# Expert weights in 2 MB chunks in a ring of nine places, with six chunks and a half expert more loaded ahead of the routing, fp32 scatter and rows in chunk order

## The chip, the cores and the metric

The kernel runs on one NeuronCore of a Trainium2 chip. The metric is device time in microseconds (us) of one execution. A program's runs come with one profiled execution, and its trace is what is read here.

## The reference

One layer of a hybrid encoder block for 256 tokens of width 1024, in fp32. First comes the front: an RMSNorm, one input projection, differential attention on one half of the columns and a Hyena long convolution (by FFT) on the other, an output projection and a residual. Then the mixture of experts, which is most of the time:

```python
logits = tok @ router_w + router_b              # 256 tokens, 32 experts
top_logit, top_e = lax.top_k(logits, 4); top_w = softmax(top_logit)
# for every expert e and its tokens xb
g = min(xb @ w_gate[e] + b_gate[e], 7); u = clip(xb @ w_up[e] + b_up[e], -7, 7)
a = (u + 1.0) * (g * sigmoid(1.702 * g))
y = a @ w_down[e] + b_down[e]                   # summed over a token's 4 experts by top_w
```

The tail adds a gated per-layer embedding (`sigmoid(h @ w_ple_gate + b) * rms_norm(p @ w_ple)`) and a last RMSNorm. Each expert has three matrices of 1024 x 1024 fp32, 12 MB in all. With these inputs the router gives tokens to 31 of the 32 experts (none to expert 14); experts 0, 3, 8, 10 and 27 have between 65 and 128 tokens, the others at most 64.

## The kernel before

It is written in Bass: five instruction streams, one per engine, ordered by semaphores alone. The order on each engine is the order of the code.

**Front.** SP (SyncE) issues every DMA. It loads the input projection's six groups of 2 MB into `ring` (lines 284 to 297), then, as projections finish, the first eight 1 MB chunks of expert 0 (L303), `w_out` (L306), the biases (L314, L315) and, after the output projection (`s["mix"]`), the last four chunks (L319). POOL (GpSimd) makes the spectrum products `Yre`, `Yim` (L373, L374), scales the router weights (L377) and splits the gate and up biases into three bf16 parts, the chain of L392 and L396; later it splits the normed tokens (L406). DVE (VectorE) scales the attention output (L1169) and the Hyena output (L1175, L1177, L1183) into `mixT`, and writes the normed tokens (`token_tile`, L1187). PE (TensorE) runs the output projection (L802), the Hyena norm sums (L796), the routing sums (L844 to L871), the first gather (L885) and `open_sums` (L877).

**Blocks.** Tokens of an expert are handled in blocks of 64 slots, so that 31 experts give 36 blocks. PE's loop body, one pass per block:

- biases (L936), then gate and up: eight chunks, each 256 rows of a matrix, four matmuls a chunk (`gate_up`, L915). Two matmuls run beside each other in the two column halves of the array, since a block has 64 slots;
- `scatter()` of the block before (L895, L897): its output rows, split into three bf16 parts, added to the sums of all tokens in four PSUM banks, eight matmuls;
- slot weights and the selection matrix of this block (L957, L959), the gather of the next block in two parts (L885, 18 and 30 matmuls) and between them the turn of the activations `act` (L966);
- down: four chunks (L979).

DVE works out `act` between gate/up and the turn: L1315, L1316, L1318, L1321. ACT (ScalarE) takes the sigmoid (L566), copies the turned activations (L571), scales the output rows (L576) and starts their split (L580), which DVE ends (L1329 to L1337).

**Weights.** The ring has 12 places of 1 MB, and four more in `wother`. SP's loop (L327 to L343) goes over the experts in order; the first four chunks of an expert go to `ring` and `wother` by turns and wait for nothing, the others wait until the same chunk of the expert before has been used in its last block (`s["used"]`, L342). So at most 16 chunks are held. The loop starts when the table of the routing is written and `open_sums` is done (L324 to L326). Rows of a chunk are dealt as `(p j) n -> p j n` with `j=2`, 8 KB in one piece for each partition; for that, tokens and activations are read by PE with a step of two (L885, L966).

**Tail.** `w_ple`, `p` and four chunks of `w_ple_gate` follow in places that the last expert frees (L346 to L354). PE: `ple(0)`, `ple(1)` (L985), the last scatter, `ple(2)`, `ple(3)`, the turn of `h` (L1003), the gate (L1016, 32 matmuls).

## Time and profile before

| | us |
|---|---|
| median of three runs | 1260.54 |
| lowest and highest | 1251.37 and 1262.45 |
| the profiled execution | 1262.02 |
| its span, first to last instruction | 1260.1 |

The span is what the rows below are measured in; 1.9 us of the execution lie around it. A time in a row counts from the span's start. A busy share says what an engine did, not what it was waited for: the chain of waits tells that.

### The profile page before, as it was taken

To read this page: it belongs to the slowest core of one execution; us is meant where nothing else is said; L and a number is where in the kernel's file an instruction comes from. 1 tells how busy PE (TensorE), PEld (TensorE's weight loads), DVE (VectorE), ACT (ScalarE), POOL (GpSimd) and SP (SyncE) were. 2 spreads that over 40 slices of the span, in tenths; PEclk is the share of its full clock that TensorE was granted. 3 is DMA by queue.
4 is the path that set the end of the run, shared out by engine and by line. 5 is a ranking of instruction groups with operands and counts; after the bars stand their busy time and mean duration, and the time that the engine had idled before them with its cause. 6 is when DMAs were issued, how large, how long until landed. Compare 5 with 4: busy or idle time off the path is not lost.

```text
span 1260.1 us, 18919 instructions
## 1 busy us (share of the span) xinstructions
PE 1187.2 (94%) x6784; PEld 513.4 (41%) x6821; DVE 375.3 (30%) x848; ACT 268.6 (21%) x465; POOL 34.0 (3%) x21
## 2 busy tenths in 40 slices
PE   6999887999999999999999998999999999999997
PEld 5677544333433334333343333333333333333343
DVE  2434664223223222232222232222222222232324
ACT  3123302111212112121121211111111211221143
POOL 0010152000000000000000000000000000000000
PEclk9999995999999999999999999999999999999988
DMA  9830404389959999794999999999999999799940
GB/s 353 303 134 1 179 1 167 134 332 423 422 203 422 422 422 423 302 424 200 383 422 421 422 421 423 422 422 421 423 421 422 421 422 422 300 423 422 421 192 33
DMA packets 67412, 420.49 MB, mean 334 GB/s; under 512 B 7943, under 2 KB 9256, under 8 KB 19784
## 3 DMA queue, kind: packets, MB, share of 16 engines
q1 hardware_dynamic: 67400, 420.32, 81.5%
q8 instruction: 8, 0.13, 0.0%
q14 instruction: 4, 0.03, 0.0%
HBM read 419.25 MB, written 1.05 MB: 334 GB/s over the span
## 4 chain that ended last, share of the span: by engine, by line
PE 68%; DMA 24%; DVE 4%; issue 1%; SPq 1%; ACT 1%; POOL 0%; DVEq 0%; ACTq 0%
PE bank L915 29%; DMA ring<-in_w_gate 21%; PE bank L979 14%; PE bank L642 5%; PE bank L885 3%; PE bank L897 3%; PE bank L1016 2%; DMA ring<-in_w_up 2%; PE bank L895 2%; PE bank L802 1%; PE bank L636 1%; PE bank L966 1%; SPq L343 1%; PE bank L957 1%; PE bank L936 1%
## 5 line engine op out<-in xcount | busy, mean ns | idle before, releaser
L915 PE MATMUL bank<-ring,shared 128*64 128x512 f32 x1792 | 403.1, 598 | 24.7 <-DMA ring<-in_w_up 12.9
L979 PE MATMUL bank<-ring,shared 128*64 128x512 f32 x1152 | 255.1, 595 | 0.0
L915 PEld LDWEIGHTS bank<-ring,shared 128*64 128x64 f32 x1792 | 125.0, 137 | 289.9 <-issue 216.2
L1329 DVE TENSOR_TENSOR shared<-shared 64x512 f32<-64x512 f32 x36 | 24.6, 684 | 416.0 <-ACT rw L580 416.0
L979 PEld LDWEIGHTS bank<-ring,shared 128*64 128x64 f32 x1152 | 79.5, 137 | 145.7 <-issue 143.9
L566 ACT ACTIVATE shared<-shared 128x512 f32<-128x512 f32 x36 | 22.7, 629 | 459.7 <-DVE shared L1315 459.7
L1315 DVE TENSOR_SCALAR shared<-bank 128x512 f32<-128x512 f32 x36 | 24.9, 692 | 311.3 <-PE bank L915 311.3
L915 PE MATMUL bank<-shared 128*64 128x512 f32 x512 | 113.7, 593 | 0.8 <-DMA shared<-in_w_up 0.5
L576 ACT ACTIVATE shared<-bank,shared 128x512 f32<-128x512 f32 x36 | 24.7, 687 | 236.9 <-PE bank L979 236.9
L642 PE MATMUL bank<-shared,ring 128*128 128x256 f32 x320 | 73.4, 389 | 1.0 <-DVE shared L1052 1.0
L897 PE MATMUL bank<-rt,shared 64*128 64x512 bf16 x144 | 56.3, 391 | 11.4 <-issue 8.9
L642 PEld LDWEIGHTS bank<-shared,ring 128*128 128x128 f32 x320 | 61.4, 194 | 13.5 <-issue 3.8
L885 PE MATMUL bank<-shared 128*128 128x64 bf16 x1776 | 64.8, 194 | 0.2 <-DVE shared L1288 0.2
L915 PEld LDWEIGHTS bank<-shared 128*64 128x64 f32 x512 | 36.3, 136 | 69.1 <-issue 59.7
L885 PEld LDWEIGHTS bank<-shared 128*128 128x128 bf16 x1776 | 61.6, 99 | 0.8 <-DVE shared L1288 0.4
L566 ACT ACT_TABLE_LOAD x36 | 46.2, 1283 | 1.3 <-issue 0.7
L802 PE MATMUL bank<-ring,shared 128*128 128x512 f32 x64 | 30.0, 622 | 2.8 <-DVE shared L1183 2.8
L895 PE MATMUL bank<-rw,shared 128*128 128x512 bf16 x72 | 28.5, 396 | 0.0
L1016 PE MATMUL bank<-ring,shared 128*128 128x512 f32 x64 | 27.7, 593 | 0.0
L568 ACT CAST shared<-bank 128x256 bf16<-128x256 f32 x36 | 13.4, 372 | 65.6 <-PE bank L959 65.6
L897 PEld LDWEIGHTS bank<-rt,shared 64*128 64x128 bf16 x144 | 13.4, 93 | 33.3 <-issue 33.3
L966 PE MATMUL bank<-cols,shared 128*128 128x128 f32 x144 | 26.0, 303 | 0.7 <-DVE shared L1321 0.7
(249 smaller groups left out, 875.5 us busy)
## 6 DMA issues: line engine op xcount, KB each, us to landing
ring<-in_w_down SPq DMA_DIRECT2D x124, 1024.0 KB, 15.9
ring<-in_w_gate SPq DMA_DIRECT2D x94, 1024.0 KB, 17.7
ring<-in_w_up SPq DMA_DIRECT2D x94, 1024.0 KB, 18.8
shared<-in_w_gate SPq DMA_DIRECT2D x30, 1024.0 KB, 19.3
shared<-in_w_up SPq DMA_DIRECT2D x30, 1024.0 KB, 21.4
ring<-in_w_in SPq DMA_DIRECT2D x6, 2048.0 KB, 14.7
ring<-in_w_out SPq DMA_DIRECT2D x1, 4096.0 KB, 12.8
ring<-in_w_ple_gate SPq DMA_DIRECT2D x4, 1024.0 KB, 17.0
```

What stands on the lines that cost most here:

```text
L566: sc.activation(sg, g, ACT.Sigmoid, scale=ALPHA).then_inc(s["sg"], 1)
L576: sc.activation(y, ps[7][:], ACT.Copy, scale=slot_w).then_inc(s["yhi"], CHUNKS // 2)
L642: m = pe.matmul(half(6 + b, c), win[grp][:, k, at:at + P], aT[:, k], start=k == 0, stop=k == KD - 1)
L802: m = pe.matmul(ps[(0, 2, 6, 7)[n]][:], mixT[:, k, P * (n // 2):P * (n // 2) + P], wout[:, k, 512 * (n % 2):512 * (n % 2) + 512], start=k ...
L885: m = pe.matmul(ps[6][:, SLOTS * k:SLOTS * k + SLOTS], tok3[n][:, i, 256 * (k // 2) + k % 2:256 * (k // 2) + 256:2], sel[:, i], start=i + ...
L895: pe.matmul(ps[2 * i + hh][:], selT[:, P * i:P * i + P], y_big[hh], start=False, stop=False, skip_group_check=True)
L897: m = pe.matmul(ps[2 * i + hh][:], selT[r, P * i:P * i + P], y_last[r, :], start=False, stop=False, skip_group_check=True)
L915: m = pe.matmul(ps[bk][64 * hh:64 * hh + 64, :], xg[:, SLOTS * k:SLOTS * k + SLOTS], w[:, j, 512 * hh:512 * hh + 512], start=False, stop=k ...
L966: m = pe.transpose(ps[5][:, P * j:P * j + P], act[:, 256 * (j // 2) + j % 2:256 * (j // 2) + 256:2], ident)
L979: m = pe.matmul(ps[7][64 * hh:64 * hh + 64, :], actT[:, at:at + SLOTS], wslot[8 + c][:, j, 512 * hh:512 * hh + 512], start=k == 0, stop=k ...
L1016: m = pe.matmul(ps[n][:], hT[:, k, P * i:P * i + P], wslot[TWICE + k // 2][:, k % 2, 512 * hh:512 * hh + 512], start=k == 0, stop=k == KD - 1)
L1315: dve.tensor_scalar(g, ps[4][:], LIMIT, None, ALU.min).then_inc(s["g"], 1)
```

## The change

**Ring.** Nine places of 2 MB, 18 MB in all. A chunk is now 512 rows of a matrix, an expert is six chunks (gate, up, gate, up, down, down), and 16 KB of a partition are one piece (`j=4`). An expert takes two thirds of the ring; `turn`, its rank among the experts used modulo three, says which. SP issues an expert's first three chunks when the expert two before has freed its last three, and the other three when the expert before has freed its first three. It also waits until the same chunk of the expert before has landed. The work buffers of the front move into the ring's places (`inside`) and into a smaller `work`.

**Ahead of the routing.** `w_out` is loaded earlier, all six chunks of expert 0 and three of expert 1 are loaded in the front; expert 1 is always counted as used. The bias loads come earlier in SP's order and POOL's split of them also waits for `s["pv"]` (the last attention product), since it writes where `v` lay.

**Block.** Output rows are no longer split: ACT copies them once, and the scatter is four fp32 matmuls of 64 rows with slot weights in the selection matrix. That matrix is two fp32 turns (`selw`). `token_tile` and the last step of `act` write their results four ways dealt (rows' order), and PE reads them in one piece. PE picks the ring places by three comparisons of `turn` ahead of gate/up and three ahead of down. A table for SP (`expert_table`) is made by four more small matmuls behind `open_sums`.

In PE's stream, between gate/up and down (banks are PSUM; `s_a` is `act` written, `s_aTe` its turned copy, `s_sTs` the selection matrix copied), before:

```order
L897 MATMUL bank<-rt,shared 128x512
L950 UNCONDITIONAL_BRANCH
L954 REGISTER_ALU
L957 MATMUL bank<-cols,shared 128x1 [waits s_g,s_sel]
L957 MATMUL bank<-cols,shared 128x1
L959 MATMUL bank<-shared 128x128 x2
L885 MATMUL bank<-shared 128x64 x18
L966 MATMUL bank<-cols,shared 128x128 [waits s_a]
L966 MATMUL bank<-cols,shared 128x128 x3
L885 MATMUL bank<-shared 128x64 x30
L971 ISA
L979 MATMUL bank<-ring,shared 64x512 [waits d_w8,s_aTe,s_sTs]
```

The first row is the last of eight scatter matmuls. The same place of PE's stream now, from the last three of four scatter matmuls (L900; L965 turns `selw`, L890 gathers, L972 turns `act`, L935 is down):

```order
L900 MATMUL bank<-work 128x512 x3
L958 UNCONDITIONAL_BRANCH
L962 REGISTER_ALU
L965 MATMUL bank<-cols,work 128x128 [waits s_g,s_sel]
L965 MATMUL bank<-cols,work 128x128
L890 MATMUL bank<-small,work 128x64 x18
L972 MATMUL bank<-cols,work 128x128 [waits s_a]
L972 MATMUL bank<-cols,work 128x128 x3
L890 MATMUL bank<-small,work 128x64 x30
L979 COMPARE_AND_BRANCH [waits s_aTe,s_sTs]
L981 REGISTER_ALU
L935 MATMUL bank<-ring,work 64x512 [waits d_w4]
```

Four matmuls are gone from the scatter and two from the selection; the wait for the turned activations has moved from the first down matmul to a comparison ahead of it.

In SP's stream, from the load of `g_ffn` to the last load ahead of the loop over experts, before:

```order
L308 DMA shared<-in_g_ffn 128x1024 [waits s_u]
L310 DMA shared<-in_b_down 32x1024 [waits s_pr]
L314 DMA shared<-in_b_gate 32x1024 [waits s_yi]
L315 DMA shared<-in_b_up 32x1024
L314 DMA shared<-in_b_gate 32x1024
L315 DMA shared<-in_b_up 32x1024
L314 DMA shared<-in_b_gate 32x1024
L315 DMA shared<-in_b_up 32x1024
L319 DMA ring<-in_w_down 128x2048 [waits s_mix]
L319 DMA ring<-in_w_down 128x2048 x3
L320 DMA shared<-in_b_ple_gate 128x1024
L321 DMA shared<-in_g_final 128x1024
```

And the same stretch now, up to SP's first read of the table:

```order
L309 DMA work<-in_g_ffn 128x1024 [waits s_pr]
L296 DMA ring<-in_w_down 128x4096 [waits s_u,s_yi]
L296 DMA ring<-in_w_down 128x4096
L315 DMA work<-in_b_down 32x1024 [waits s_prep]
L316 DMA work<-in_g_final 128x1024
L296 DMA ring<-in_w_gate 128x4096 [waits d_w0,s_mix]
L296 DMA ring<-in_w_up 128x4096 [waits d_w1]
L296 DMA ring<-in_w_gate 128x4096 [waits d_w2]
L322 DMA work<-in_b_ple_gate 128x1024 [waits s_opened]
L323 DMA work<-in_g_ple 128x1024
L327 TENSOR_LOAD table [waits s_tabr]
```

Expert 0's down chunks have moved ahead of `mix`, three chunks of expert 1 stand in their place, and the bias loads have gone ahead of this stretch.

The core of the diff:

```diff
-CHUNKS = 12
-TWICE = 4
+CHUNKS = 6
+AHEAD_OF_ROUTE = 2
+THIRDS = ((0, 1), (2, 0), (1, 2))
+PLACES = (2, 3, 4, 5, 6, 7, 8, 0, 1)
...
-        ring = sb("ring", [P, 12, 2048])
+        ring = sb("ring", [P, 9, SLOT])
...
-            return w[0, ex, 256 * c:256 * c + 256].rearrange("(p j) n -> p j n", j=2)
+            return w[0, ex, 512 * c:512 * c + 512].rearrange("(p j) n -> p j n", j=4)
...
+        def slot_of(turn, c):
+            return PLACES[3 * THIRDS[turn][c // 3] + c % 3]
...
+            sp.wait_ge(s["proj"], 4)
             sp.dma_start(wout, a["w_out"][0].rearrange("(k p) n -> p k n", p=P)).then_inc(d_wout, 16)
+            for c in range(4):
+                sp.wait_ge(s["proj"], 6 + 2 * c)
+                load_first(0, c)
+            sp.wait_ge(s["sc"], 4)
             for n in range(PARTS):
...
+            load_first(0, 4)
+            load_first(0, 5)
...
             sp.wait_ge(s["mix"], 4)
+            for c in range(3):
+                sp.wait_ge(d_w[c], 16)
+                load_first(1, c)
...
+                    for t in range(3):
+                        with sp.If(turn_ == t):
+                            for c, (w, half_) in enumerate(CH):
+                                sp.wait_ge(s["used"], earlier + (c + 4) if c < 3 else before + (c - 2))
+                                sp.wait_ge(d_w[c], landed)
+                                sp.dma_start(wslot[slot_of(t, c)], next_expert_rows(a[w], ex, half_)).then_inc(d_w[c], 16)
...
             pool.wait_ge(d_bias, 16 * 2 * PARTS)
+            pool.wait_ge(s["pv"], 4)
...
-                            sc.activation(y, ps[7][:], ACT.Copy, scale=slot_w).then_inc(s["yhi"], CHUNKS // 2)
-                            sc.wait_ge(s["yhi"], b * CHUNKS + CHUNKS // 2)
-                            for hh in range(2):
-                                r = slice(64 * hh, 64 * hh + 64)
-                                sc.copy(y_big[hh][r, :], y[r, :]).then_inc(s["yhi"], CHUNKS // 4)
+                            sc.copy(y, ps[7][:]).then_inc(s["ye"], CHUNKS)
...
                         r = slice(64 * hh, 64 * hh + 64)
-                        pe.matmul(ps[2 * i + hh][:], selT[:, P * i:P * i + P], y_big[hh],
-                                  start=False, stop=False, skip_group_check=True)
-                        m = pe.matmul(ps[2 * i + hh][:], selT[r, P * i:P * i + P], y_last[r, :],
+                        m = pe.matmul(ps[2 * i + hh][:], selT[r, P * i:P * i + P], y[r, :],
                                       start=False, stop=False, skip_group_check=True)
...
             for n in range(4):
                 open_sums(n)
+            expert_table()
...
+                            for t in range(3):
+                                with pe.If(turn_ == t):
+                                    for c in range(4, CHUNKS):
+                                        pe.wait_ge(d_w[c], loaded + 16)
+                                        down(c, wslot[slot_of(t, c)])
...
-                            dve.tensor_tensor(act, u, sg, ALU.mult).then_inc(s["a"], 1)
+                            dve.tensor_tensor(act.rearrange("p (j q) -> p q j", j=4), u.rearrange("p (q j) -> p q j", j=4),
+                                              sg.rearrange("p (q j) -> p q j", j=4), ALU.mult).then_inc(s["a"], 1)
```

The split of the output rows on DVE (L1329 to L1337) is removed whole. In the tail, the gate waits for both halves of the turned `h`, and its weights come in two loads of 2 MB.

## Rows read from the trace of the kernel before

**Rows 1.** The page: rate in 40 slices of the span; the instruction queues (packets, MB, share).

```profile
GB/s 353 303 134 1 179 1 167 134 332 423 422 203 422 422 422 423 302 424 200 383 422 421 422 421 423 422 422 421 423 421 422 421 422 422 300 423 422 421 192 33
q8 instruction: 8, 0.13, 0.0%
q14 instruction: 4, 0.03, 0.0%
```

**Rows 2.** Stretches: length, busy PE, PEld, DVE, ACT, POOL, clock, DMA share, GB/s.

```profile
24.00:42.00 18.00, 18.00 (x78) 13.96 (x77) 6.89 (x19) 1.89 (x4) 0.00 (x0) 1.00 1.06 369
582.00:598.00 16.00, 16.00 (x80) 5.50 (x78) 4.39 (x12) 3.37 (x5) 0.00 (x0) 1.00 0.00 1
598.00:1060.00 462.00, 432.66 (x2655) 161.75 (x2666) 115.61 (x272) 87.01 (x144) 0.00 (x0) 1.00 1.01 419
880.00:910.00 30.00, 27.39 (x169) 9.91 (x166) 7.23 (x17) 5.44 (x9) 0.00 (x0) 1.00 1.01 422
```

**Rows 3.** The chain of waits, one block: start us, us, what.

```profile
634.30 7.02 PE bank L979 x32
...
641.75 13.73 PE bank L915 x64
...
658.05 0.54 PE bank L957 x4
658.58 0.13 PE bank L959 x2
...
659.24 0.56 PE bank L966 x4
...
660.67 1.43 PE bank L979 x5
```

**Rows 4.** Timeline of that block: DVE's first and last step to `act`.

```profile
655.53 0.69 DVE L1315 TENSOR_SCALAR shared<-bank 128x512 f32<-128x512 f32 x1 [7.17 <-PE bank L915]
...
657.58 0.69 DVE L1321 TENSOR_TENSOR shared<-shared 128x512 f32<-128x512 f32 x1
```

**Rows 5.** The chain of waits, whole span.

```profile
73.10 1.06 PE bank L667 x8
74.16 1.71 PE bank L659 x4
...
216.96 0.99 PE bank L936 x3
...
1060.21 1.94 PE bank L915 x8
...
1199.22 7.04 PE bank L979 x32
...
1215.92 5.42 PE bank L985 x8
...
1223.17 27.64 PE bank L1016 x64
```

**Rows 6.** SP's timeline: DMA issues.

```profile
597.76 0.33 SPq L343 DMA_DIRECT2D ring<-in_w_gate  x1
...
641.35 0.33 SPq L343 DMA_DIRECT2D ring<-in_w_down  x1
644.71 0.34 SPq L339 DMA_DIRECT2D shared<-in_w_gate  x1
```

**Rows 7.** Timeline of DVE and POOL in the front.

```profile
144.28 0.88 DVE L1169 SCALAR_TENSOR_TENSOR shared<-shared,small 128x256 f32<-128x256 f32 x2
...
157.19 1.89 POOL L392 CAST shared<-shared 96x2048 bf16<-96x2048 f32 x1 [13.70 <-DMA shared<-in_b_up]
159.15 4.06 POOL L396 TENSOR_TENSOR shared<-shared 64x2048 f32<-64x2048 f32 x1
160.33 5.19 DVE L1183 SCALAR_TENSOR_TENSOR shared<-shared,cols 128x256 f32<-128x256 f32 x2
```

**Rows 8.** The page, DMA issues: KB each, median us to landing.

```profile
shared<-in_b_gate SPq DMA_DIRECT2D x3, 128.0 KB, 2.7
```

More of the change, by code:

```diff
@@ new lines, in build @@
+        wslot = [ring[:, c].rearrange("p (j n) -> p j n", j=4) for c in range(9)]
+        win = [ring[:, n].rearrange("p (k n) -> p k n", k=KD) for n in range(6)]
+        wout = ring[:, 0:2].rearrange("p a n -> p (a n)").rearrange("p (k n) -> p k n", k=KD)
+        prod = place(0, 2048).rearrange("p (n c) -> p n c", n=4)
+        xn = place(2048, 2048).rearrange("p (i d) -> p i d", i=TI)
+        E = place(4096, 2048).rearrange("p (s c i k) -> p s c i k", s=2, c=2, i=TI)
+        diffT = place(6144, 1024).rearrange("p (s j q) -> p s j q", s=2, j=TI)
@@ L177, in tiny @@
+        g, u, sg, act = (place(at, 512) for at in (7168, 7680, 8192, 8704))
+        bple, gfin = place(2048, D), place(3072, D)
+        hT = place(4096, 2048).rearrange("p (k t) -> p k t", k=KD)
+        e = [place(6144, D), place(9216, D)]
+        final = place(7168, 2048).rearrange("p (i d) -> p i d", i=TI)
+        squares = place(7168, D)
+        gple = place(10240, D)
         def tiny(at, n, p=P):
@@ L345, in _ @@
[L345 to L354 removed]
+            sp.dma_start(gple, a["g_ple"][0:1, :].to_broadcast([P, D])).then_inc(d_gains, 16)
@@ new lines, in _ @@
+            sp.wait_ge(s["tabr"], 4)
+            before = sp.value_load(table[0:1, TE:TE + 1], min_val=0, max_val=CHUNKS * NB)
+            for c in range(3, CHUNKS):
+                sp.wait_ge(s["used"], before + (c - 2))
+                sp.wait_ge(d_w[c], 16)
+                load_first(1, c)
+            with sp.Fori(0, NE - AHEAD_OF_ROUTE) as ex:
+                before = sp.value_load(table[0:1, bass.ds(ex + (TE + 1), 1)], min_val=0, max_val=CHUNKS * NB)
+                after = sp.value_load(table[0:1, bass.ds(ex + (TE + 2), 1)], min_val=0, max_val=CHUNKS * NB)
+                with sp.If(before + 1 <= after):
+                    landed = sp.value_load(table[0:1, bass.ds(ex + (TL + 2), 1)], min_val=32, max_val=16 * NX)
+                    turn_ = sp.value_load(table[0:1, bass.ds(ex + (TS + 2), 1)], min_val=0, max_val=2)
+                    earlier = sp.value_load(table[0:1, bass.ds(ex + (TF + 2), 1)], min_val=0, max_val=CHUNKS * NB)
+                    for t in range(3):
[4 more added lines that the diff above has]
+                                sp.dma_start(wslot[slot_of(t, c)], next_expert_rows(a[w], ex, half_)).then_inc(d_w[c], 16)
+                    sp.wait_ge(d_w[0], 16)
@@ L917, in gate_up, with down @@
                 m.then_inc(s["used"], 1)
-            pe.wait_ge(s["tabr"], 3)
+            def down(c, w):
+                for j in range(4):
+                    at = P * j + SLOTS * (c - 4)
+                    for hh in range(2):
+                        m = pe.matmul(ps[7][64 * hh:64 * hh + 64, :], actT[:, at:at + SLOTS], w[:, j, 512 * hh:512 * hh + 512],
+                                      start=c == 4 and j == 0, stop=c == 5 and j == 3)
+                m.then_inc(s["used"], 1)
+            pe.wait_ge(s["tabr"], 2)
             blocks = pe.value_load(table[0:1, TE + NE - 1:TE + NE], min_val=0, max_val=CHUNKS * NB)
@@ L956, in _ @@
                             for i in range(TI):
-                                pe.matmul(ps[4][:, S:S + 1], selw[:, i], ones[:, 0:1], start=i == 0, stop=i == 1)
-                            for i in range(TI):
-                                m = pe.matmul(ps[4][:, P * i:P * i + P], sel2[:, i], ident16, start=True, stop=True)
+                                m = pe.transpose(ps[4][:, P * i:P * i + P], selw[:, i], ident)
                             m.then_inc(s["sT"], 1)
```

418 lines of the change are left out of this document (185 added, 233 removed).

## The prediction

> **What bounds the kernel now.** I read the page's rate by slices first [rows 1], then stretches of it [rows 2], then the chain of waits [rows 3, 5], then the timelines of one block, of SP and of the front [rows 4, 6, 7]. The slices show a front of eight slices with little traffic, then a rate of 422 GB/s with holes. The holes are not the memory's: from 582 to 598 us nothing moves at all while PE is busy all the time [rows 2]. There the 16 places are full, because expert 10 has two blocks and frees nothing in its first. So the second half of the kernel has two limits by turns. Where PE is the limit, a block takes 660.67 - 634.30 = 26.37 us from down to down [rows 3]. Where the weights are, an expert of one block takes as long as its 12 MB, 12.58 MB / 422 GB/s = 29.83 us, or 2.486 us per 1 MB chunk [rows 2]; PE then waits. 31 experts cost the DMA 925 us and 36 blocks cost PE 949 us, so the two are nearly even, and the order of the experts decides. Up to expert 10 the two-block experts let the DMA run ahead and stop; from there to expert 27 all have one block, and the traffic is one unbroken stretch: it begins with the issue at 597.76 [rows 6] and ends when PE gets the last up chunk of expert 27 at 1060.21 [rows 5]. These are 16 experts without the four chunks already there and without the last four (down): 184 chunks, 184 x 2.486 = 457.4, and 5.05 us for the start, 462.45 in all. After it PE is the limit again, to the end of the last down at 1199.22 + 7.04 = 1206.26 [rows 5], 146.05 us.
>
> So the time is front, 14 blocks to the restart, that stretch, the rest, and the tail. I go through these five.
>
> **The front.** `expert_table` puts four matmuls behind `open_sums`, with a trip to DVE and back between the third and the fourth; I estimate 1.2 us. The bias split on POOL is the other edit. Before, its first step waited 13.7 us for the biases and began at 157.19; while its second ran (159.15 to 163.21), two L1183 on DVE took 5.19 us, where two L1169 of the same shape, with nothing on POOL, took 0.88 [rows 7]. DVE waits there until POOL's instruction ends. Now the bias loads stand ahead of `g_ffn` in SP's stream instead of behind `yi`, so they land before POOL is free, and the split starts 13.7 us earlier, near 143.5, right under the L1169 at 144.28. The four L1169 will end with the split, near 158, and the Hyena steps queued behind them on DVE come 8 us later; L1183 is then free of it and gains 6 us. What is lost is PE's order: the Hyena norm sums stand in its queue ahead of 12 matmuls of the output projection (two records each of 0.432 us, as L1016's 27.64 / 64 in rows 5, so 10.4 us), which ran during DVE's stall before and now wait for it. I take 2.5 us for that. `token_tile` in two steps adds 0.3. In all +4.0; the bounds are -2 (L1183's 6 us are won and nothing else is late) and +7.
>
> **A block on PE.** The eight bf16 scatter matmuls take from L915's end, 641.75 + 13.73 = 655.48, to 658.05: 2.57 us [rows 3]. The four fp32 ones of 64 rows alternate between the two row halves of the array. The scores (L667) do the same with 256 columns: eight records in 1.06 us, where eight in sequence would be 8 x 0.216 = 1.73; that is five steps of 0.213, each pair of halves overlapping. At 512 columns five steps are 2.13 us. If nothing overlapped it were 3.46, as L659, 64 rows in one half, needs over 0.42 per record [rows 5]; the L667 row is the nearer. So -0.4 (bounds -0.4 and +0.9). The selection goes from 0.54 + 0.13 to two fp32 turns at 0.14 (L966: 0.56 for four): -0.4. Reading `act` in one piece instead of with a step of two I put at 0.1 of the 0.56 (bounds 0 and 0.2). Against that stand two new costs. First, with 0.8 us less ahead of it, PE comes to the turn of `act` at 658.4, just as `act` is ready (657.58 + 0.69 = 658.27, rows 4), so that any slowing of that last step on DVE is paid in full. It now writes each element 512 bytes from the one before; no row has such a write. Below it is nothing, above I take a doubling, 0.69. No row leans to either end; I take 0.3, a little under the middle. Second, the wait for the turned `act` has moved onto a comparison, so one to three comparisons lie open between that wait and down. Below it is nothing; above, SP's whole step from one expert to the next, 644.71 - 641.35 = 3.36 us with some twenty instructions [rows 6]. Two comparisons of such instructions are a tenth of it, 0.3, less 0.05 that the gather still covers: 0.25, near the lower end. The block: 26.37 - 0.4 - 0.4 - 0.1 + 0.3 + 0.25 = 26.0, or 0.37 less, with bounds of 25.5 and, everything against it, 30.9. The comparisons ahead of gate/up cost nothing: PE's queue is filled by 7 us of down there. Without that lead they would cost the same 0.25 again.
>
> DVE's and ACT's split of the rows goes; in a block it was hidden behind 13.73 us of gate/up, so nothing is won there. The place of it is the tail.
>
> **The restart.** Before, SP's first issue waits until five chunks are used in expert 10's second block; now until one of 2 MB is. That is 3 x 13.73 / 8 = 5.15 us earlier in the block. So the restart is at 597.76 + 4.0 - 13 x 0.37 - 0.2 (the first block, with no scatter) - 5.15 = 591.6. The six chunks loaded ahead of the routing do not enter: at 582 to 598 the ring is full already, and it will be full at the same place again, however early the first experts came.
>
> **The stretch.** Of the 16 experts' 192 MB, three chunks of 2 MB are there and two are not needed, 192 - 6 - 4 = 182 MB, at the old rate 182 x 2.486 = 452.4 us. The pieces double from 8 to 16 KB. With pieces of 2 KB the rate was 369 [rows 2], or 89 ns for a piece on one of 16 engines, against 311 ns for 8 KB; a line through both has 37 ns per KB and 15 ns for each piece, and gives 606 ns for 16 KB, 29.1 us an expert. Below I set 29.1, above no change, 29.83; I take 29.4. So 445.9 + 5.05 = 451, and the last up chunk of expert 27 is there at 1042.5 (before: 1060.2). SP's added waits for landed chunks cost nothing here, since up to six chunks stay issued.
>
> **The rest and the tail.** The rest is 146.05 + 1.72 (a last chunk of 2 MB is worked off instead of 1 MB) - 6 x 0.37 = 145.5, so that down ends at 1188. Before, from there to the gate's start it took 1223.17 - 1206.26 = 16.9 us, in which PE waited for the split and ran `ple(2)`, `ple(3)` at 5.42 instead of 3.45 [rows 5]. Now 3.45 + 2.1 (scatter) + 3.45 + 3.0 (turn of `h` and its copies, both halves) = 12.0. The rest of the tail stays. The span then ends 53.9 - 4.9 = 49.0 after down, at 1237.0. With 1.9 us around it that is 1239 against the profiled 1262.0; that execution lay 1.5 above the median, so I predict 1237 against 1260.5.
>
> **The rivals.** *Jumps cost a fetch (slower).* The three copies of gate/up and of down lie one behind the other, and each block jumps over two of each. If a jump to code that is not at hand costs a fetch, the one ahead of down is open. The smallest loads landed in 2.7 us [rows 8]; at 2.7 a block, PE is the limit throughout: 221 + 36 x 28.7 = 1254 for the last down, and with 49.0 of tail and 0.4 around it a run of 1304. It turns slower from 1.5 us a block: 221 + 36 x 27.5 = 1211, where before ended at 1206 and the tail gives 4.9. For it: PE's loop grows by 80 matmuls. Against it: the instruction queues brought 12 packets in the whole span [rows 1], with 36 passes that also jumped over a copy of four chunks, and no idle showed. The Trainium skill, Runtime: NRT & Kernel Launch, section Instruction fetch mechanics, says that a taken branch to a page outside the window forces a DMA fetch before execution goes on; by that this rival is the rule, and twelve packets speak for code that stayed.
>
> *The handover and the rate give nothing.* `act` doubles to 1.38 us, which eats the block's gain, and 16 KB pieces are no faster. Then 597.76 + 4.0 - 5.15 + 5.05 + 452.4 + 147.8 = 1201.9, run 1251. For it: no row shows either gain. Against it: each would have to fail. The Trainium skill, Advanced Engine Details and Errata, section Memory Cachelines, says that a different 16-byte line per access is penalised; no row here shows such a write, and by it the doubling would be the likelier end.
>
> *The preload counts.* Six more chunks ahead, 14.9 us, stay ahead through to expert 27: 1222. For it: the DMA costs 925 us against PE's 949, so a lead kept would end its turn as the limit nearly. Against it: the idle DMA at 582 to 598 [rows 2].
>
> **How the numbers follow.** The forecast's own range is 1226 to 1250: 0.4 us in 19 blocks (8), 5 to 6 us of rate, 3 to 6 of front, not all on one side. I give it 0.53, the handover 0.20, the preload 0.15, the jumps 0.12. The range 1222 to 1254 leaves out the jumps and the ends of the others. A measurement of this kernel can tell about 1%, 12.6 us, from no change. Faster by over 1% (below 1247.9) is the preload, most of the forecast and a quarter of the handover: 0.70. Within 1%: 0.18. Slower: 0.12.
>
> **What would show it.** Right: blocks of 25.7 to 26.4 us on PE ahead of expert 16; the hole in the traffic before the restart still there but ending earlier in the block; an expert in the stretch in 29.1 to 29.8 us; L1169 slow and L1183 quick in the front; a gate that starts 12 us after the last down. Wrong: PE idle ahead of down by over 0.5 us, a scatter of over 3 us, an `act` step of over 1 us, more instruction packets, or no hole at all near expert 10.

## The result and the profile after

The changed kernel takes 1249.99 us (median of 18 runs, 1248.70 to 1251.57) against 1258.31 for the kernel before (18 runs, 1249.41 to 1262.45): a ratio of 0.9937, 95% interval 0.9921 to 0.9953, or 0.6% less. The forecast was 1.9% less. The profiled execution of the changed kernel took 1250.49 us with a span of 1248.7, that of before 1262.02 with 1260.1; between these two the difference is 11.4 us of span, three more than between the medians. The time of the kernel before goes with its granted clock: of 56 runs of it beside the experiments, 12 with a mean clock of 0.980 took 1261.0 to 1263.0 us and 8 with 0.988 to 0.990 took 1249.4 to 1252.0, while the changed kernel's 18 lie at 0.980 to 0.982. So at 0.980, the clock of both profiles, the change is worth some 12 us, and against the highest clock hardly any; what lifts the clock there stays open, as no profile shows it. The one profiled execution of the last version below was disturbed (4220.54 us) and is left out, so no rows of that version are shown.

The page of the changed kernel, as [rows 1], with three of its groups of instructions:

```profile
GB/s 352 310 135 68 144 121 202 35 293 429 428 192 428 429 428 428 271 428 277 299 429 428 428 429 429 428 428 428 429 428 428 428 429 428 428 428 429 418 35 34
...
q8 instruction: 11, 0.18, 0.1%
...
L935 PE MATMUL bank<-ring,work 128*64 128x512 f32 x1152 | 255.1, 595 | 13.9 <-issue 11.2
...
L1343 DVE TENSOR_TENSOR work<-work 128x512 f32<-128x512 f32 x36 | 38.0, 1056 | 1.2
L972 PE MATMUL bank<-cols,work 128*128 128x128 f32 x144 | 23.6, 287 | 15.2 <-DVE work L1343 15.2
```

The rate is 428 to 429 GB/s where it was 422. In the groups stand two waits that [rows 3] do not have: PE ahead of down (L935) for "issue", that is for nothing but its own stream, and PE ahead of the turn of `act` (L972) for DVE's last step (L1343), which takes 1056 ns where L1321 took 0.69 us [rows 4].

Stretches, as [rows 2] (length, busy PE, PEld, DVE, ACT, POOL, clock, DMA share, GB/s): the hole ahead of the restart, the whole stretch bounded by weights, and `open_sums` in the front, which the last section comes back to.

```profile
582.00:600.00 18.00, 17.22 (x126) 7.29 (x124) 4.05 (x9) 4.04 (x6) 0.00 (x0) 1.00 0.00 0
600.80:1049.50 448.70, 419.86 (x2626) 163.20 (x2622) 64.73 (x144) 64.65 (x96) 0.00 (x0) 1.00 1.00 427
...
214.50:221.70 7.20, 7.20 (x13) 2.53 (x11) 0.00 (x0) 1.87 (x2) 0.00 (x0) 0.50 0.00 0
```

The hole is still there, and as empty as before. SP's timeline gives the issue that ends it, which answers to [rows 6]:

```profile
570.68 0.33 SPq L344 DMA_DIRECT2D ring<-in_w_gate  x1
600.79 0.33 SPq L344 DMA_DIRECT2D ring<-in_w_up  x1
```

One block on PE's timeline, from the end of gate/up to down, the block of [rows 3] before and one of now (the last brackets hold the idle time before and what ended it):

```profile
655.74 0.39 PE L897 MATMUL bank<-rt,shared 64*128 64x512 bf16 x1 [0.26 <-issue]
...
657.98 0.61 PE L957 MATMUL bank<-cols,shared 128*128 128x1 f32 x4
...
658.55 0.69 PE L885 MATMUL bank<-shared 128*128 128x64 bf16 x18
659.08 0.72 PE L966 MATMUL bank<-cols,shared 128*128 128x128 f32 x4
659.64 1.04 PE L885 MATMUL bank<-shared 128*128 128x64 bf16 x30
660.60 7.09 PE L979 MATMUL bank<-ring,shared 128*64 128x512 f32 x32
```

```profile
664.00 1.99 PE L900 MATMUL bank<-work 64*128 64x512 f32 x8
665.92 0.44 PE L965 MATMUL bank<-cols,work 128*128 128x128 f32 x2
666.20 0.69 PE L890 MATMUL bank<-small,work 128*128 128x64 bf16 x18
667.27 0.66 PE L972 MATMUL bank<-cols,work 128*128 128x128 f32 x4 [0.39 <-DVE work L1343]
667.76 1.04 PE L890 MATMUL bank<-small,work 128*128 128x64 bf16 x30
668.96 3.23 PE L935 MATMUL bank<-ring,work 128*64 128x512 f32 x14 [0.15 <-issue]
```

From the start of each to the start of the next: the scatter 1.92 (before 2.24, and 0.26 of idle time ahead of it that is gone), the selection 0.28 (0.57), the first part of the gather with the wait 1.07 (0.53), the turn 0.49 (0.56), the second part with the idle time 1.20 (0.96). These are 4.96 us; before they were 4.86, and 5.12 with the idle time. This is the shortest of three kinds of block. The chain of waits shows that, with front and tail, as [rows 3, 5]:

```profile
211.88 2.74 PE bank L890 x48
214.62 7.12 PE bank L882 x8
...
222.88 3.22 issue
226.11 1.06 PE bank L918 x4
...
616.17 7.09 PE bank L935 x32
...
642.81 7.09 PE bank L935 x32
...
695.33 7.09 PE bank L935 x32
...
1049.47 3.68 PE bank L926 x16
...
1197.55 1.58 issue
1199.12 3.69 PE bank L988 x8
...
1211.64 27.74 PE bank L1029 x64
```

From down to down: 26.64, 26.15, 26.37 us, and so on by turns; 28 blocks in which PE was the limit have a mean of 26.38. Before it was 26.37 to 26.38: the block did not get shorter at all. The steps of 0.25 us follow `turn`: PE idles 0.15, 0.38 or 0.65 us ahead of down, by whether the first, second or third copy is the one.

The front, as [rows 7], on DVE and POOL:

```profile
144.25 5.51 DVE L1182 SCALAR_TENSOR_TENSOR ring<-work,small 128x256 f32<-128x256 f32 x2
...
153.06 4.89 DVE L1182 SCALAR_TENSOR_TENSOR ring<-work,small 128x256 f32<-128x256 f32 x2
...
166.45 0.88 DVE L1196 SCALAR_TENSOR_TENSOR ring<-ring,cols,work 128x256 f32<-128x256 f32 x2
...
195.73 3.87 DVE L1202 SCALAR_TENSOR_TENSOR work<-h,small,work 128x512 f32<-128x512 f32 x2
```

```profile
145.36 4.12 POOL L401 TENSOR_TENSOR work<-work 64x2048 f32<-64x2048 f32 x1
...
196.11 2.59 POOL L408 TENSOR_TENSOR work<-work 128x1024 bf16<-128x1024 f32 x1 [4.00 <-ACT work L534]
```

The split of the biases now stands under L1182 (before L1169), which ends with it at 157.95, as foreseen; and `token_tile` (L1202) takes 3.87 us beside POOL's split of the tokens, where it took 1.28 in one step.

By the five stretches of the prediction, each from the rows above and [rows 5, 6]:

| stretch | before | forecast | measured |
|---|---|---|---|
| to the first block | 216.96 | 221.0 | 226.11 |
| from there to the restart (600.79) | 380.80 | 370.6 | 374.68 |
| the stretch, to 1049.47 | 462.45 | 451.0 | 448.68 |
| the rest, to the end of the last down | 146.05 | 145.5 | 148.08 |
| the tail, to the span's end | 53.84 | 49.0 | 51.15 |
| sum | 1260.1 | 1237.1 | 1248.7 |

### The profile page after: what moved, and what is told of

Same layout as the page of the kernel before. It is cut to its first block, busy times and chain, and to the rows that moved or that the text cites. A ratio compares the mean times of both kernels' runs of the same rounds, so it can differ in the third digit from the quotient of the medians.

```text
span 1248.7 us, 17943 instructions
## 1 busy us (share of the span) xinstructions
PE 1157.4 (93%) x6680; PEld 510.0 (41%) x6681; DVE 268.5 (22%) x564; ACT 218.0 (17%) x357; POOL 33.3 (3%) x20
## 4 chain that ended last, share of the span: by engine, by line
PE 61%; DMA 25%; DVE 9%; issue 3%; ACT 1%; SPq 0%; DVEq 0%; ACTq 0%
PE bank L926 27%; DMA ring<-in_w_up 21%; PE bank L935 15%; PE bank L638 5%; DMA ring<-in_w_down 4%; PE bank L1029 2%; DVE work L1343 2%; PE bank L890 2%; PE bank L798 2%; DVE work L1340 1%; DVE work L1338 1%; PE bank L972 1%; PE bank L632 1%; PE bank L918 1%; DVE ring L1182 1%
## 5 line engine op out<-in xcount | busy, mean ns | idle before, releaser
L926 PE MATMUL bank<-ring,work 128*64 128x512 f32 x2304 | 505.8, 594 | 16.2 <-DMA ring<-in_w_up 8.7
L926 PEld LDWEIGHTS bank<-ring,work 128*64 128x64 f32 x2304 | 169.7, 137 | 332.0 <-issue 293.2
L935 PE MATMUL bank<-ring,work 128*64 128x512 f32 x1152 | 255.1, 595 | 13.9 <-issue 11.2
L1337 DVE TENSOR_SCALAR work<-bank 128x512 f32<-128x512 f32 x36 | 24.9, 692 | 756.2 <-PE bank L926 756.2
L935 PEld LDWEIGHTS bank<-ring,work 128*64 128x64 f32 x1152 | 82.2, 137 | 159.4 <-issue 157.1
L638 PE MATMUL bank<-ring 128*128 128x256 f32 x320 | 73.5, 389 | 1.0 <-ACT ring L427 1.0
L900 PE MATMUL bank<-work 64*128 64x512 f32 x288 | 71.5, 615 | 0.0
L638 PEld LDWEIGHTS bank<-ring 128*128 128x128 f32 x320 | 61.5, 195 | 13.5 <-issue 3.8
L890 PE MATMUL bank<-small,work 128*128 128x64 bf16 x1776 | 64.9, 194 | 0.3 <-DVE small L1302 0.3
L576 ACT COPY work<-bank 128x512 f32<-128x512 f32 x36 | 21.1, 585 | 250.1 <-PE bank L935 250.1
L890 PEld LDWEIGHTS bank<-small,work 128*128 128x128 bf16 x1776 | 62.8, 99 | 1.4 <-DVE small L1302 0.6
L900 PEld LDWEIGHTS bank<-work 64*128 64x128 f32 x288 | 24.8, 186 | 46.1 <-issue 46.1
L1343 DVE TENSOR_TENSOR work<-work 128x512 f32<-128x512 f32 x36 | 38.0, 1056 | 1.2
L972 PE MATMUL bank<-cols,work 128*128 128x128 f32 x144 | 23.6, 287 | 15.2 <-DVE work L1343 15.2
L572 ACT COPY work<-bank 128x512 f32<-128x512 f32 x36 | 21.1, 585 | 44.3 <-PE bank L972 44.3
L798 PE MATMUL bank<-ring 128*128 128x512 f32 x64 | 28.8, 603 | 0.0
```

The lines of the kernel that those rows point to most:

```text
L638: m = pe.matmul(half(6 + b, c), win[grp][:, k, at:at + P], aT[:, k], start=k == 0, stop=k == KD - 1)
L798: m = pe.matmul(ps[(0, 2, 6, 7)[n]][:], mixT[:, k, P * (n // 2):P * (n // 2) + P], wout[:, k, 512 * (n % 2):512 * (n % 2) + 512], start=k ...
L890: m = pe.matmul(ps[6][:, SLOTS * k:SLOTS * k + SLOTS], tok3[n][:, i, P * k:P * k + P], sel[:, i], start=i + n == 0, stop=i * n == (TI - 1) ...
L900: m = pe.matmul(ps[2 * i + hh][:], selT[r, P * i:P * i + P], y[r, :], start=False, stop=False, skip_group_check=True)
L926: m = pe.matmul(ps[bk][64 * hh:64 * hh + 64, :], xg[:, SLOTS * k:SLOTS * k + SLOTS], w[:, j, 512 * hh:512 * hh + 512], start=False, stop=k ...
L935: m = pe.matmul(ps[7][64 * hh:64 * hh + 64, :], actT[:, at:at + SLOTS], w[:, j, 512 * hh:512 * hh + 512], start=c == 4 and j == 0, stop=c ...
```

## The experiments

Each is an edit of the changed kernel, so 1250.0 us is what a time is held against; a ratio is to the kernel before, measured on the same chip.

**The waits ahead of down.**

```diff
-                            pe.wait_ge(s["sTs"], b + 1)
-                            pe.wait_ge(s["aTe"], b + 1)
                             for t in range(3):
                                 with pe.If(turn_ == t):
+                                    pe.wait_ge(s["sTs"], b + 1)
+                                    pe.wait_ge(s["aTe"], b + 1)
                                     for c in range(4, CHUNKS):
```

> The two waits of PE ahead of down (turned act, turned selection) stand inside each of the three copies of down instead of ahead of the comparisons that choose one. My theory (the comparisons are open, one to three of them, because they stand behind the wait): PE's idle time ahead of down, now 0.15, 0.38 and 0.65 us by the copy, goes to under 0.1 in all three, the block goes from 26.38 to about 26.0, and with some twenty blocks on the path the run ends 6 to 8 us earlier, near 1243. Rival (the steps of 0.25 us are fetches of code or the time of the turned act itself): the blocks still differ by the copy, and the run stays within 2 us of the changed kernel.

1243.4 us (ratio 0.988, 0.984 to 0.992). PE's timeline, down of a block of the third turn and of one of the first:

```profile
636.02 7.09 PE L935 MATMUL bank<-ring,work 128*64 128x512 f32 x32 [0.20 <-DMA ring<-in_w_down]
...
662.01 3.23 PE L935 MATMUL bank<-ring,work 128*64 128x512 f32 x14
```

The trace of the changed kernel has the comparisons by themselves, on PE's sequencer (ns: least, median, most):

```profile
L979 PEldq COMPARE_BRANCH  x108: 68/206/323, 246.8 to 1193.4; - x108
```

In the blocks whose down starts at 642.81, 668.96 and 695.33, one that goes on to the next copy takes 206 to 208 ns and one that enters its copy 68 to 75. With the edit, the idle time is gone for two turns, and 0.20 of 0.65 is left for the third. (The timeline puts the 0.20 down to a transfer that had long landed.) The mean block is 26.05 us, 0.33 less; twenty of them on the path are 6.6, and the run is 6.6 less. The comparisons are the cost: they now run while the gather does, and take as long as before. Code that has to be brought would not have gone away with a wait moved.

**How `act` is written.**

```diff
-dve.tensor_tensor(act.rearrange("p (j q) -> p q j", j=4), u.rearrange("p (q j) -> p q j", j=4),
-                  sg.rearrange("p (q j) -> p q j", j=4), ALU.mult).then_inc(s["a"], 1)
+dve.tensor_tensor(act, u, sg, ALU.mult).then_inc(s["a"], 1)
...
-pe.transpose(ps[5][:, P * j:P * j + P], act[:, P * j:P * j + P], ident)
+pe.transpose(ps[5][:, P * j:P * j + P], act[:, j:512:4], ident)
```

> DVE writes act in its own order (all in one piece), and PE's four turns read every fourth column of it. My theory (the write with 512 bytes from element to element is what the step costs more): the act step goes from 1.056 to 0.69 us, PE's wait for it from 0.39 us a block to under 0.1, the block from 26.38 to 26.0, the run to about 1243. Rival (the step is slow for another reason, as the place of act in memory): the step stays over 1 us. Second rival (the gain moves into PE's turns, which now read in steps): the four turns take 0.3 us longer and the block stays at 26.3 or more.

1244.7 us (0.989, 0.985 to 0.992). The groups of its page:

```profile
L972 PE MATMUL bank<-cols,work 128*128 128x128 f32 x144 | 27.0, 310 | 2.0 <-DVE work L1343 1.0
...
L1343 DVE TENSOR_TENSOR work<-work 128x512 f32<-128x512 f32 x36 | 24.9, 692 | 1.2
```

The step is back at 692 ns and PE's wait for it fell from 15.2 us to 1.0 in all. The turns, read with a step, last 310 instead of 287 ns. The block is 26.11, 0.27 less and not 0.38: 0.09 went to the turns. The idle time ahead of down is as it was, 0.15, 0.38 and 0.65.

> Both edits: the waits inside the copies of down, and act written in its own order. My theory: the two costs are independent, the block is 25.6 us, 0.75 less, twenty times that is 15 us, the run about 1235. Rival (one cover serves both, so that PE only waits elsewhere, for ACT's copy of the turned act): the block is 26.0, as with one edit alone, and the run about 1243.

Both edits in one kernel: 1238.05 us (0.983, 0.980 to 0.987), block 25.80. The two gains add to within 0.02 us (0.33 + 0.27 against 0.58), and the block is 0.57 shorter than before the change. This is the block that the forecast of 26.0 was about, and a little more.

**Reading with a step in place of writing with one.** On top of the waits inside, DVE walks in the order of the result:

```diff
-act.rearrange("p (j q) -> p q j", j=4), u.rearrange("p (q j) -> p q j", j=4)
+act.rearrange("p (j q) -> p j q", j=4), u.rearrange("p (q j) -> p j q", j=4)
```

and so do `sg` and the operands of `token_tile`.

> As the run with the waits inside the copies of down (1243.4 us, block 26.05), and besides DVE walks act and the tokens in the order of the result: it writes one element behind the other and reads its two inputs with 16 bytes from one to the next, where it now writes with 512 bytes from one to the next (act) and reads in one piece. My theory (only the scattered write has a price): the act step is 0.69 us as with act in its own order, the four turns on PE keep 0.29 us each since they read in one piece, the block is 25.65 us, the two halves of token_tile take 0.69 us each, and the run is near 1234. Rival (any step of 16 bytes or more costs, to read as to write): the act step is 1.05 us or, with two inputs read so, up to 1.4 us, the block 26.0 to 26.4 and the run 1243 to 1250.

1245.6 us (0.990, 0.986 to 0.994); its page has

```profile
L1343 DVE TENSOR_TENSOR work<-work 128x512 f32<-128x512 f32 x36 | 39.3, 1091 | 1.2
```

The block is 26.09 where the waits alone gave 26.05. My theory falls and the rival holds: reading two inputs with 16 bytes from one to the next costs 1091 ns, writing with 512 bytes 1056. Both walks, each with a new 16 bytes at every element, are dear; others were not measured. The Trainium skill, Advanced Engine Details and Errata, section Memory Cachelines, says that SBUF has lines of 16 bytes and that a different line at each access is penalised; the trace agrees, 692 against 1056 and 1091 ns for the same 512 elements.

**The table ahead.** The small matmuls of `expert_table` go ahead of `open_sums`, the last of them behind its first pair:

```diff
-            for n in range(4):
-                open_sums(n)
-            expert_table()
+            expert_table()
+            open_sums(0)
+            later_table()
+            for n in range(1, 4):
+                open_sums(n)
```

> The small matmuls for the table of experts stand ahead of open_sums and behind its first pair instead of behind the last. My theory (after the trip to DVE at the end PE's queue is empty, so that the register loads and comparisons ahead of the first block lie open for 3.22 us): the first block starts at 222 to 223 instead of 226.1, and the whole run ends 3 to 4 us earlier, near 1246.5. Rival (the 3.22 us are code that has to be brought, whatever stands in the queue): the idle time ahead of the first block stays at about 3 us and the run within 1.5 us of the changed kernel.

1246.7 us (0.990, 0.987 to 0.994), 3.3 less. PE's timeline:

```profile
216.20 5.49 PE L884 MATMUL bank<-work,pwT 32*128 32x512 f32 x6
221.61 1.07 PE L922 MATMUL bank<-work,rt 96*64 96x512 bf16 x4
```

The 3.22 us of "issue" ahead of the first block are gone; the first block starts 4.5 earlier, of which 1.1 were there at the gather already.

**The split of the biases, twice.** POOL waits for `mixa` (attention's half of the mixed input); in the second version `s["mixh"]` stands there (the whole of it):

```diff
             pool.wait_ge(s["pv"], 4)
+            pool.wait_ge(s["mixa"], 4)
```

> POOL's split of the biases waits until DVE has written the four mixed heads of attention (L1182), so that the two no longer lie side by side. My theory (DVE stands still there while POOL works, and PE's order of the out-projection carries that delay on): L1182 goes from 5.51 and 2.10 us to about 0.9 a pair, the first block starts 2 to 3 us earlier than 226.1, the run ends near 1247.5. Rival (the front was delayed by token_tile and the table alone): DVE's step gets short, but the gather still starts within 0.5 us of 211.9 and the run stays within 1.5 us of the changed kernel. A second way to lose it: the split then falls on the Hyena steps that follow on DVE, which get longer in turn.

1253.3 us (0.997, 0.995 to 0.999; ten runs of 1249.48 to 1254.85, the profile is of that of 1249.48): nothing is won. L1182 (here L1183) takes 0.88 a pair, but the steps behind it, next to POOL's L402 (149.58 to 153.70), take it over:

```profile
149.71 0.47 DVE L1189 SCALAR_TENSOR_TENSOR ring<-ring,cols,bank 128x256 f32<-128x256 f32 x1
150.21 3.78 DVE L1191 TENSOR_TENSOR ring<-ring,work 128x256 f32<-128x256 f32 x1
```

> POOL's split of the biases waits until the whole mixed input of the out-projection is written (both halves). My theory (POOL only stops DVE's steps that have two inputs in SBUF; between 171 and 186 DVE has only steps that read PSUM or small columns): no DVE step in the front is stretched by the split, the Hyena steps end 4 to 8 us earlier than now, and the first block starts 3 to 5 us earlier than 226.1; run near 1246. Rival (PE's order, not DVE, sets the front): DVE's steps get short, and the first block starts within 1.5 us of the changed kernel's. A second way to lose it: the split now stops the residual steps, and ends too late for the loads behind it in SP's stream.

1240.9 us (0.987, 0.982 to 0.992; two runs near 1238.1 and two near 1243.5, the profile is of one of 1238.21). L1191 takes 0.43 us now, and the chain of waits has

```profile
201.52 2.74 PE bank L891 x48
204.26 3.84 PE bank L883 x8
...
212.46 1.06 PE bank L919 x4
```

The gather starts at 201.5 instead of 211.9, and in this execution `open_sums` takes 3.84 instead of 7.12 us, since the granted clock was up again (below); so up to 3.3 of the 9.1 us gained are the clock's and not the split's. Of the two DVE steps beside each other above, the one with an input in PSUM (`bank`) is not touched by POOL, the one with two inputs in SBUF waits. The Trainium skill, SBUF — State Buffer, section Who interferes with whom, gives this as the rule: a step of DVE with two SBUF inputs contends with a GpSimd step that reads SBUF, for a pair of ports that is an exclusive lock, and outside the two-port modes a step with at most one SBUF input does not; the trace agrees, 0.47 beside 3.78. Nor is every step without a second tensor free of POOL: in the changed kernel L1235, a `tensor_scalar` of 128x32, takes 2.03 us beside POOL's L408 (190.00 to 192.12) and 0.24 for the second tile, with POOL idle.

**The tokens in their own order.** `token_tile` is one plain step again, and the gather reads every fourth column of the tokens as weights.

```diff
-                            m = pe.matmul(..., tok3[n][:, i, P * k:P * k + P],
+                            m = pe.matmul(..., tok3[n][:, i, 512 * (k // 4) + k % 4:512 * (k // 4) + 512:4],
```

> DVE writes the tokens in their own order in one step a tile, and PE's gather reads every fourth column of them as its weights. My theory: token_tile goes from 1.96 and 3.87 us a tile to about 1.3, the gather starts 1.5 to 2 us earlier (near 210), and the gather's matmuls keep their time. Run near 1248. Rival (the cost moves to PE): the weight loads of the gather take longer with a step than the 98 ns that they take now, and since the gather runs once a block with 48 of them, the block gets longer by up to 2 us and the run up to 40 us.

1247.0 us (0.9925, 0.990 to 0.995), 3.0 less. A tile takes 1.28 us, the gather starts at 210.15, 1.7 earlier. But `open_sums` was short here too, 3.89 us, and the two of the ten runs with a mean granted clock of 0.980 and 0.981 took 1250.23 and 1250.49: how much of the 3.0 is the tokens' and how much the clock's is not shown, and the 1.7 are the most that the trace gives the tokens. The rival is right in kind and not in size: a weight load of the gather lasts 117 ns instead of 99, and a block is 26.41 instead of 26.38.

**The preload.** Expert 1's first three chunks are loaded behind the table, not in the front.

```diff
             sp.wait_ge(s["mix"], 4)
-            for c in range(3):
-                sp.wait_ge(d_w[c], 16)
-                load_first(1, c)
...
             before = sp.value_load(table[0:1, TE:TE + 1], min_val=0, max_val=CHUNKS * NB)
+            for c in range(3):
+                sp.wait_ge(d_w[c], 16)
+                load_first(1, c)
```

> The first three chunks of expert 1 are loaded only after the table of experts is written, instead of during the front. My theory (the ring is full at expert 10 either way, so that a lead won in the front is lost there): the traffic still stops for some 15 us ahead of the issue at 600.8, that issue stays where it is to 1 us, and the run stays within 2 us of 1250. Rival (the lead stays through to expert 27): three chunks of 4.9 us, so that the run ends up to 14.7 us later, near 1264.

1250.5 us (0.994, 0.992 to 0.997): no difference. The issue that ends the hole is at 601.15 (600.79 with the preload). The half expert loaded ahead gives nothing: the full ring at expert 10 takes that lead.

**The length of a piece.**

```diff
-w[0, ex, 512 * c:512 * c + 512].rearrange("(p j) n -> p j n", j=4)
+w[0, ex, 512 * c:512 * c + 512].rearrange("(b p j) n -> p b j n", b=2, j=2)
```

> Each chunk stays one transfer of 2 MB with one issue, but each of the 128 partitions takes it as two pieces of 8 KB from two places instead of one piece of 16 KB. Other weight rows then meet the activations, in the same amount of work. My theory (the rate hangs on the length of a piece): the rate in the unbroken stretch falls from 428 to 422 GB/s, an expert takes 29.8 us instead of 29.37, the stretch is 7 us longer and the run near 1257. Rival (the rate hangs on the 2 MB of a transfer, half as many issues): 428 GB/s and 1250 as in the changed kernel.

This kernel leaves the tokens and `act` in the order of the 16 KB pieces, so that each row of a weight meets another's input: what it computes is not the layer, while the work and the routing ahead of it are the same. 1257.0 us (1.0015, 0.999 to 1.004), 7.0 more. Its stretches show

```profile
640.00:1040.00 400.00, 369.58 (x2346) 144.13 (x2346) 58.86 (x133) 58.17 (x87) 0.00 (x0) 1.00 1.01 422
```

So the higher rate comes from the 16 KB in one piece and not from the 2 MB of a transfer. And these 7 us are nearly all of the 8.3 between the medians: with pieces of 8 KB the change shows no gain there.

**The tail's register.** PE reads the last `turn` once ahead of the loop.

> PE reads the turn of the last expert's places from the table once ahead of the loop over the blocks, instead of between the last down and the tail; the comparisons stay where they are. My theory (part of the 1.58 us ahead of the first tail matmul is that load): the idle time there goes to 0.5 to 1.1 us, and the span ends as much earlier after the last down. The wait for the table ahead of the first block may grow by as much, since two more of its parts must be written. Rival (the 1.58 us are the loop's own way out): it stays at 1.5.

One run: 1254.42 us, too few for a verdict on the time. The idle time ahead of the first tail matmul fell from 1.58 to 0.92, but the one ahead of the first block rose from 3.22 to 4.57 us:

```profile
229.29 1.06 PE L918 MATMUL bank<-work,rt 96*64 96x512 bf16 x4 [4.57 <-issue]
...
1202.67 3.69 PE L989 MATMUL bank<-ring 128*128 128x512 f32 x8 [0.92 <-issue]
```

By these two gaps the edit loses 0.7 us. That it pays where the load has a cover, as behind the table's early matmuls, is argued and not shown. The front of this execution was late before the edit could act: the gather starts at 213.71 instead of 211.88.

**All together.** The waits inside, `act` and the tokens in their own order, the split behind `mixh`, the table ahead and the tail's register early, in one kernel.

> All edits that took time away in the runs by themselves: the waits inside the copies of down, act and tokens in their own order, POOL's split behind the whole mixed input, the table's matmuls ahead, the tail's register early. Each theory as the runs bear it out: -11.9 (the first two), -9.1 (the split), -3.3 (the table), -1.5 (the tokens, less what their gather costs), -1 (the tail), so 1250 - 26.8 = 1223, if they add. Rival (the front and the block feed one stretch that the weights bound, and a lead is lost in the full ring): the stretch does not move with the start, and the run ends at 1232 or later.

1224.6 us (median of six runs, 1223.23 to 1226.17), a ratio of 0.974, 0.970 to 0.978. This version is 25 us faster than the changed kernel and 34 faster than the one before. The sum of the single gains was 26.8 us, to 1223, and 25.4 came: they nearly add, and the rival (1232 or later) is out. It is not a clean sum, as the gains of the split and of the tokens hold some of the clock's 3.3 us; that the weights' stretch moved with the start is inferred from the time, without a trace.

## Why the prediction missed

The direction was right and the size was two to three times too big: 23 us of span were forecast, 11.4 came between the two profiles and 8.3 between the medians. The time lies at the upper end of the forecast's own range (1226 to 1250), and within 1% of before, which had been given 0.18. By the table of stretches the misses are +5.1 in the front, +4.1 ahead of the restart, -2.3 in the stretch, +2.6 in the rest and +2.2 in the tail.

**The block is the step that failed.** It was to be 26.0 and stayed at 26.38. The scatter saved more than taken, some 0.6 instead of 0.4: 0.32 on its matmuls (2.24 to 1.92), and the 0.26 of idle time ahead of the first one, which the prediction's 2.57 had counted as matmuls. The selection saved 0.29 instead of 0.4, the turn 0.07 instead of 0.1. Both new costs were mis-sized and took all of it. The act step was to cost 0.3 and lengthens the way to the turn by 1.07 - 0.53 = 0.54: 0.39 of waiting and 0.15 that the gather's last matmuls had overlapped with the turn and no longer do. The comparisons were to cost 0.25 and cost 0.24, 0.47 or 0.74 by the turn (1.20 - 0.96 for the first, the further idle time for the others), 0.48 in the mean. I had called two comparisons 0.3 in all; one step to the next copy is 0.25 by itself. The runs with one edit each bear the two costs out: 0.33 came back with the waits moved, 0.27 with `act` plain, 0.58 with both. The Trainium skill, Advanced Engine Details and Errata, section Control Flow Timing, has some 108 ns for a compare-and-branch; here it took 206 to 208 ns where it went on to the next copy and 68 to 75 where it entered one, and the measurement decides. The signs that the prediction had named as "wrong" were there: PE idle over 0.5 us ahead of down (one turn of three), an act step over 1 us, and more instruction packets (eleven for eight), though no idle time went with these. Of the signs named as "right", blocks of 25.7 to 26.4 us came true by a range that also holds a block that had not changed. A term with bounds of 0 and 0.69 had been put near its middle when no row spoke for it; it came out at 0.37 on DVE, and the wait was all on the path, as foreseen, because the other edits had used up the slack. That is the step: the block's sum missed by 0.38, some 0.24 of it at the act step's wait and some 0.23 at the comparisons, while the other terms gave back some 0.1. The missing 0.38 in 13 blocks ahead of the restart and 6 in the rest are 7 us.

**The front** was +4.0 and is +9.15. The part that was worked out from rows, POOL under DVE and PE's order, came as said: at the first norm's reciprocal the kernel is 2.8 us late (183.88 against 181.07; 2.5 forecast). Missed was `token_tile`, 0.3 forecast, 2.0 us measured: from that reciprocal to the gather's start it is 26.03 us before, 28.00 now, and 26.02 in the run with the tokens in their own order, so it is the form of the tokens. Part of it falls on small routing steps that now lie beside POOL's split of the tokens: L1235 takes 2.03 us (its like before, L1218, 1.26) and L1238 2.16 (L1221, 0.25). And `expert_table` was 1.2 and is 1.14 of matmuls plus 3.22 of loads and comparisons that `open_sums` had covered until then: before, PE's sequencer began its first load of the table at 209.25 and was through at 213.4, under `open_sums` (209.77 to 216.9). A trip to DVE at the end of a queue empties it; what the queue had hidden lies open.

**The restart** moved as forecast: 5.3 us earlier in its block (3.47 us behind the start of gate/up, before 8.77; 5.15 forecast), and the difference to 591.6 is that of the front and of 13 blocks. **The stretch**: 29.4 us an expert forecast; 12.58 MB at 428 GB/s are 29.4. It was 2.3 us shorter than forecast, and why stays open. **The tail**: 12.0 forecast from the last down to the gate, 14.1 measured. The split's removal gave its part: PE waits for no split, and the granted clock, before 0.58 from 1212 to 1216 us and 0.50 to 1219, is 1.00 there now, so that the second pair of `ple` takes 3.63 us and not 5.42. But 1.58 us are a register load and comparisons on PE, which stood in no term, and the `ple` pairs and the turn of `h` are some 0.2 to 0.3 longer each than taken.

**The rivals.** The one with a fetch at each jump is out: eleven packets of instructions in place of eight [rows 1], and the idle time left with a wait moved. The Trainium skill, Runtime: NRT & Kernel Launch, section Instruction fetch mechanics, would have a fetch for jumps outside the window; no row here shows one in a block. The preload that counts is out by the run without it. The nearest was "the handover and the rate give nothing", 1251: right in the handover, though `act` came to 1.06 and not to 1.38 and the comparisons made up the rest; wrong in the rate, which did give its 7 us; and near in sum only since the front cost more.

## What to carry to other kernels

A comparison on PE cost no idle time while the gather ahead of it ran (two turns of three), and its whole time right behind a wait or an emptied queue; so put the wait inside the branch, behind the comparison, and put small dependent matmuls ahead of long ones, not behind. When an edit shortens one side of a handover, look at the other side's chain before counting the gain: the slack that hid a slower step may be the time saved. An overlap of POOL and DVE was not mended by moving POOL a little: look for a stretch where DVE's steps read PSUM.

## What the runs showed of the hardware

- A step of DVE over 512 fp32 elements: 692 ns in one piece, 1056 written with 512 bytes from one to the next, 1091 with two inputs read at 16 bytes from one to the next.
- The rate of weights into SBUF: 422 GB/s in pieces of 8 KB and 428 to 429 in pieces of 16 KB, with 2 MB a transfer in both.
- A `COMPARE_BRANCH` on PE's sequencer: 206 to 208 ns where it went on to the next copy, 68 to 75 where it entered one.
- Four fp32 matmuls of 64 rows, in two halves of the array by turns, took 1.92 us for 512 columns.
- The granted clock in the routing. In the changed kernel `open_sums` runs at 0.50, the lower level, 1.2 GHz (the third stretch shown of it), as it does before. In the version with the split behind `mixh`, whose stretches stand below, the same matmuls run at a mean of 0.94 and take 3.84 us instead of 7.12. Ahead of them PE had waited for DVE again and again, and was granted 0.50 there, as the second row shows.

```profile
204.20:208.00 3.80, 3.80 (x10) 1.60 (x8) 0.00 (x0) 1.87 (x2) 0.00 (x0) 0.94 0.00 0
186.00:200.00 14.00, 7.77 (x40) 6.71 (x40) 10.35 (x39) 4.63 (x7) 6.59 (x3) 0.50 0.80 341
```

What decides in which executions it comes back early stays open; it is worth 3.3 us in `open_sums`.
